# Taking out 28 products that nobody reads, in a two-block transformer kernel

## What was changed

The two calls of `stay_busy(9)` in the routings and the loop of six in the last expert group are taken out, and the second attention asks for none in place of four. `stay_busy` also held a wait for the VectorE's last-but-one read of a bank; it goes with the calls. Nothing else is changed, and the call of `stay_busy(7)` in `norm` stays.

```diff
-            attention(len(units1), S1, V1, lambda i: 2 * (units1[i][0] + 1), pt1, pr1, ("out", 1, 0), 4, 4,
+            attention(len(units1), S1, V1, lambda i: 2 * (units1[i][0] + 1), pt1, pr1, ("out", 1, 0), 4, 0,
                       None, None, n["act"])
...
                 for t in range(NT):
                     turn_tokens(mhT, t)
-                stay_busy(9)
                 from_dve()
...
                 turn_tokens(xT, 1)
-                stay_busy(9)
                 from_dve()
...
                 whole_rows(0)
                 whole_rows(1)
-                for _ in range(6):
-                    nc.tensor.matmul(banks[2][:, 0:T], ones[:, :], tab[:, 0:T], start=True, stop=True,
-                                     skip_group_check=True)
                 half_rows(0)
                 spread_half(0)
                 half_rows(1)
```

## What the kernel has to compute

```python
def dsa_mixer(q, k, v, q_idx, k_idx, w_idx):
    ...
        _, sel = lax.top_k(idx_score, n_keep)
        kg = kk[b_i, sel]
        vg = vv[b_i, sel]
        qc = lax.dynamic_slice_in_dim(q, t0, Q_BLOCK, axis=1).reshape(B, Q_BLOCK, G, R, D)
        s = jnp.einsum('bqgrd,bqkgd->bgrqk', qc, kg) * scale
        mask = (sel <= tq[None, :, None])[:, None, None]
        o = jnp.einsum('bgrqk,bqkgd->bqgrd', masked_softmax(s, mask), vg)
...
def expert_choice_moe(h, w_router, w_gate, w_up, w_down):
    b, n, d = h.shape
    cap = EC_FACTOR * n // N_EXPERTS                      # 2 * 256 // 16 = 32 tokens for each of 16 experts
    aff = jax.nn.softmax(jnp.einsum('bnd,de->bne', h, w_router).astype(jnp.float32), axis=-1)
    g, idx = lax.top_k(jnp.swapaxes(aff, 1, 2), cap)
    xs = jax.vmap(lambda hb, ib: hb[ib])(h, idx)
    hid = jax.nn.silu(jnp.einsum('becd,edf->becf', xs, w_gate)) * jnp.einsum('becd,edf->becf', xs, w_up)
    y = jnp.einsum('becf,efd->becd', hid, w_down) * g[..., None].astype(h.dtype)
    return jax.vmap(lambda yb, ib: jnp.zeros((n, d), h.dtype).at[ib.reshape(-1)].add(yb.reshape(-1, d)))(y, idx)
```

## Where the time went without the edit

| | before |
|---|---|
| median of 3 runs | 1627.48 us (1627.26 to 1627.68) |
| the profiled execution's own time | 1627.38 us |
| its span in the profile | 1625.5 us |
| TensorE (PE) busy | 1509.4 us, 93% |
| VectorE (DVE) busy | 692.6 us, 43% |
| ScalarE (ACT) busy | 342.0 us, 21% |
| GpSimd (POOL) busy | 107.2 us, 7% |
| chain that ended last | PE 78%, DMA 10%, issue 3%, ACT 2%, POOL 2%, DVE 1% |
| products of `stay_busy` (L767), all calls | 44 instructions, 10.8 us busy |
| products of the loop in `last_group` (L1949) | 12 instructions, 2.9 us busy |
| mean granted TensorE clock | 0.981 of full speed |

### Profiler output for the unedited kernel

One profiled execution on the slowest core, in us unless ns is written; L12 is line 12 of the kernel. 1 busy time (PEld: TensorE's weight loads), 2 busy tenths in 40 slices (PEclk: granted clock), 3 DMA queues, 4 the chain that ended last, 5 costly groups with the idle time before them and its releaser, 6 DMA issues.

```text
span 1625.5 us, 22121 instructions
## 1 busy us (share of the span) xinstructions
PE 1509.4 (93%) x9337; PEld 1084.4 (67%) x9337; DVE 692.6 (43%) x1591; ACT 342.0 (21%) x812; POOL 107.2 (7%) x127
## 2 busy tenths in 40 slices
PE   6999999999998999999999999999999999995656
PEld 3785888888766888888778869545444776742212
DVE  2335476777236487887324144212212524310111
ACT  3134300000215320010242253211010443311100
POOL 0005000000005010000201130000000103000000
PEclk9999999999999999999999999999999999998888
DMA  9759888985862657875633435499999335699997
GB/s 358 237 207 319 302 295 332 343 327 219 254 180 104 259 186 279 310 258 189 238 134 123 157 155 226 161 409 409 408 408 394 127 145 207 258 403 409 409 409 308
DMA packets 169782, 441.18 MB, mean 271 GB/s; under 512 B 8746, under 2 KB 22740, under 8 KB 169684
## 3 DMA queue, kind: packets, MB, share of 16 engines
q1 hardware_dynamic: 168880, 439.32, 72.5%
q10 hardware_dynamic: 804, 0.45, 0.1%
HBM read 438.71 MB, written 1.05 MB: 271 GB/s over the span
## 4 chain that ended last, share of the span: by engine, by line
PE 78%; DMA 10%; issue 3%; ACT 2%; POOL 2%; PEld 1%; SPq 1%; DVE 1%; ACTq 0%; PEldq 0%; DVEq 0%; POOLq 0%
PE bank L711 75%; DMA scr<-in_w_up 4%; PE bank L722 2%; POOL scr L2514 2%; DMA ring<-in_w_down 2%; DMA scr<-in_w_gate 1%; DMA ring<-in_w_gate 1%; PEld bank L711 1%; DMA ring<-in_l_w_in 1%; SPq L643 1%; PE bank L767 1%; ACTq L2278 0%; POOL scr L2526 0%; ACT scr L2113 0%; ACT scr L2275 0%
## 5 line engine op out<-in xcount | busy, mean ns | idle before, releaser
L711 PE MATMUL bank<-hT,ring 128*128 128x256 f32 (+1 forms) x2352 | 455.9, 381 | 3.4 <-DMA ring<-in_l_w_in 2.8
L711 PEld LDWEIGHTS bank<-hT,ring 128*128 128x128 f32 (+1 forms) x2352 | 374.6, 177 | 83.0 <-issue 11.0
L711 PE MATMUL bank<-scr,ring 128*128 128x256 f32 (+4 forms) x1788 | 381.3, 378 | 2.8 <-ACT scr L2170 0.9
L711 PEld LDWEIGHTS bank<-scr,ring 128*128 128x128 f32 (+2 forms) x1788 | 315.5, 185 | 54.6 <-issue 9.3
L2664 DVE SCALAR_TENSOR_TENSOR scr<-scr,csil 128x512 f32<-128x512 f32 x420 | 293.3, 753 | 3.2
L711 PE MATMUL bank<-scr 128*32 128x512 f32 (+8 forms) x1504 | 201.6, 425 | 13.2 <-ACT scr L2482 3.8
L711 PE MATMUL bank<-ring,scr 128*32 128x512 f32 (+5 forms) x1472 | 176.1, 569 | 22.6 <-DMA ring<-in_w_down 14.2
L711 PEld LDWEIGHTS bank<-scr 128*32 128x32 f32 (+4 forms) x1504 | 123.0, 152 | 87.5 <-issue 74.9
L711 PEld LDWEIGHTS bank<-ring,scr 128*32 128x32 f32 (+2 forms) x1472 | 67.0, 118 | 121.7 <-issue 87.7
L2514 POOL TENSOR_SCALAR scr<-scr,small 128x256 f32<-128x256 f32 (+2 forms) x88 | 79.9, 925 | 656.6 <-DVE small L2753 523.9
L2078 ACT ACTIVATE scr<-bank 128x256 f32<-128x256 f32 x42 | 16.1, 384 | 415.2 <-PE bank L711 415.2
(11 more groups left out here) (322 smaller groups left out, 1064.4 us busy)
## 6 DMA issues: line engine op xcount, KB each, us to landing
ring<-in_w_down SPq DMA_DIRECT2D x25, 2048.0 KB, 23.8
scr<-in_w_ada SPq DMA_DIRECT2D x23, 2048.0 KB, 9.6
ring<-in_w_gate SPq DMA_DIRECT2D x23, 2048.0 KB, 14.7
scr<-in_w_up SPq DMA_DIRECT2D x19, 2048.0 KB, 22.2
scr<-in_l_mod_w SPq DMA_DIRECT2D x14, 2048.0 KB, 16.1
ring<-in_w_up SPq DMA_DIRECT2D x13, 2048.0 KB, 16.2
ring<-in_l_mod_w SPq DMA_DIRECT2D x10, 2048.0 KB, 11.9
ring<-in_l_ffn_wg SPq DMA_DIRECT2D x10, 2048.0 KB, 12.9
```

Source lines behind the costliest of these rows:

```text
L711: ins = nc.tensor.matmul(out, lhsT, rhs, start=start, stop=stop, skip_group_check=True)
```

## Expected

The prediction took TensorE, busy for 93% of the span, to bound the kernel. Its terms, -0.4 + 2.5 + 2.5 + 1.0 = +5.6 us, gave 1633 us, range 1628 to 1639, with 0.72 for slower by over 0.2%.

## Timing with the edit

Change in run time: +0.27%.

| | before | after |
|---|---|---|
| median | 1629.73 us (11 runs, 1626.86 to 1631.54) | 1633.78 us (11 runs, 1630.07 to 1636.66) |
| ratio after / before | | 1.0027, 95% interval 1.0018 to 1.0036 |

The kernel became slower by 0.27%, which is 4.4 us of 1629.73 (2.9 to 5.9). The ratio is estimated from all runs; the two medians alone differ by 4.05 us. The kernel before now has eight runs more than when the forecast was made, and its median rose from 1627.48 to 1629.73 us: its runs scatter over 4.7 us.

What follows compares the result with a forecast made beforehand.

Steps and rivals of the forecast that it cites:

- The products are hidden behind VectorE, and taking them out saves about 0.4 us: First routing: the next transpose starts perhaps 0.4 us sooner; second routing: products only fill VectorE's wait, so nothing is gained.
- The clock is low when the gathers begin, and costs 2.5 us in each: Both routings: without fillers TensorE does almost nothing before the gathers, so the clock is low; estimated +2.5 us in each.
- Everything behind the gather shifts by its delay: Expert stage after each routing: all that follows shifts by the gather's estimated 2.5 us.
- The last group loses about 1 us: Last expert group: sixteen products after the gap lose 1.45 us, part hidden by weights, some added by the spread; 1 us net.
- Nothing in the attention, since GpSimd sets the pace: Second attention: GpSimd sets the pace, so removing its products was given no term in the sum.
- The other side, that the clock stays up: Clock stays up through gaps or drops only where hidden; only 0.4 us saved, 1627.1 us; chance of within 0.2%: 0.22.

## Looking back

### Why the prediction was right

The forecast was 1633 us, slower by over 0.2%; 1633.78 us was measured, 0.27% slower than the kernel before in the same set of runs. The sum was 5.6 us and the measured difference 4.4 us (2.9 to 5.9). That the time itself fits so closely is partly luck: the kernel before, run more often, had a median 2.25 us above the 1627.48 us from which the sum started, and the medians differ by 4.05 us and not by 5.6; the two nearly cancel.

**The main cause** is the granted clock behind the gaps that the removed products had filled, shown best in the two routings. While VectorE chooses tokens, TensorE now has nothing to do, and the gather that follows runs partly at the lower level of 1.2 GHz: 32 instructions took 5.35 us at a clock of 0.71 and 6.56 us at 0.56 where they had taken 4.04 us at 1.00, and the experts start later by what is lost. With only the routings' products out the kernel took 1632.52 us, 0.11% above before (0.03 to 0.20%), and the gathers 6.00 and 5.51 us. With 36 transposes of a table, equally unread, in place of each routing's nine products, the gathers took 4.04 us again and the time was 1630.65 us, not above before (-0.18 to 0.0%). The wait that went with the removed calls is not the cause: with that wait kept and only twelve transposes in each gap, the gathers took 6.38 and 6.37 us. By time the routings make 1.8 of the 4.4 us (0.5 to 3.3).

- **The products are hidden behind VectorE, and taking them out saves about 0.4 us.** Right. The first gather started 0.49 us sooner against VectorE's last step; in the second routing nothing was saved. The chain of waits ran along TensorE for 78%, which is less than the forecast's "nearly all", but this entered no term.
- **The clock is low when the gathers begin, and costs 2.5 us in each.** Right in the mechanism, mixed in the size: 1.31 us in the first and 2.53 us in the second. In two more traces with the gaps open or mostly open it was 1.96 and 1.47 us, and 2.34 and 2.33 us. The first routing's term, estimated at 2.5, was the one most over-sized. One thing the forecast had otherwise: in the second routing the clock was low before the gap began (0.60 from 1412 to 1415 us), and the removed products had raised it (0.84 over them, 1.00 in the gather) rather than kept it up.
- **Everything behind the gather shifts by its delay.** Right. The second expert stage spends most of its chain waiting for weights (145 of 206 us in the trace before), yet of the 7.54 us by which its first products were late, 7.35 us were still there at the third down piece of the last group: transfers are issued as TensorE frees buffers, and the first issues behind the second gather moved with it, from 1423.27 to 1430.80 us.
- **The last group loses about 1 us.** Near: 0.71 us here. The 16 instructions behind the gap took 3.52 us instead of 1.92, and the wait for the fourth piece took in 0.9 us of what was lost (the spread came 8.93 us late, the fourth piece's products 8.06). But two other traces without these products lost 3.3 us, with the low clock lasting through the spread; both executions took longer than the medians of their runs, 1636.22 and 1634.25 us against 1633.42 and 1631.00.
- **Nothing in the attention, since GpSimd sets the pace.** A little off: 0.57 us here, and 2.37 us in the trace with the attention's products alone out. GpSimd did not set the pace everywhere: between two of its steps 16 instructions of TensorE took 3.13 us instead of 1.72, at a clock of 0.52, and stood on the chain of waits.
- **The other side, that the clock stays up.** It didn't happen in the routings' gathers in any of the three traces with the gaps open or half filled.

What stays open is how much the attention and the last group add to the time. With both of these out and the routings kept the kernel was 0.15% slower (0.04 to 0.26%), but with the last group's alone out the ratio was 0.9995 (0.9986 to 1.0004), and with the attention's alone 1.0002 (0.9992 to 1.0011). Nor is the 0.15% theirs alone: in that trace the second gather, its products kept, took 5.57 us instead of 4.04. The traces show a loss of 0.7 to 3.3 us in the last group whenever its products are out, and of -0.05 to 2.4 us in the attention; the runs scatter by more than that, and by time neither is told apart from nothing when it is taken out alone. Only the routings' part is confirmed in both directions, by taking the work out and by putting other work in.

### What to carry to other kernels

Work that nobody reads can be free and yet needed. Before taking it out, look at what stands on either side of it: if the engine has a gap there and products on the path right behind it, price the products at the lower clock, and subtract only what the removed work really delayed. The size of a filler matters: twelve transposes, 1.47 us in the first gap, left the gather behind it slow, and 36, of 4.09 us, did not.

### What the hardware showed that was not expected

- In these two gaps float32 transposes did for the clock what the products had done: 36 of them ran at 1.00 in the first routing, and in the second they began low, with a mean of 0.81, and the gather behind them had 1.00. The Trainium skill, page TensorE: Matmul & The Clock Gate, section Part 4: PE-mode transpose, says that transposes don't count as a busy TensorE in the same way; here the measurement decides against it, for transposes as this kernel makes them.
- The same order of work doesn't always get the same clock. With the first routing's nine products in place and the same 2.57 us of waiting behind the transposes that follow them, the gather took 4.04 us in three traces and 5.57 us in a fourth, the one with only the attention's products out, whose window for it stands at the end of this section.
- A filler that runs faster ends sooner, and a slow gather was seen behind it: nine products in the second routing took 4.79 us when they began at a low clock and left the gather at 4.04 us; they took 4.05 us when the clock was already full, and the gather took 5.57 us. That the earlier end is the cause isn't shown: in the same trace the first gather followed 2.57 us of waiting and ran at full clock.
- The clock also fell where TensorE had no gap. In the kernel before, the router's logits ahead of the first routing ran back to back, and the granted clock was 1.00 from 1008.3 to 1011.9 us and 0.50 from 1011.9 to 1018.6, with TensorE busy all that time. So a gap isn't the only thing that goes ahead of a low clock here.
- The stretch that no experiment touched, the first 188 us, alone differed by 2.28 us between two profiled executions, 1.67 us of it in 32 instructions that had a clock of 1.00 in one and 0.72 in the other. An effect of 0.1% is seen in such a kernel only by many runs, or stretch by stretch in the trace.

The window of the slow gather with its nine products in place, in the kernel without the attention's four (the clock is the 0.68):

```profile
1034.90:1040.30 5.40, 5.38 (x32) 5.38 (x33) 0.90 (x4) 0.59 (x1) 0.00 (x0) 0.68 0.00 0
```
